# The end of a decoder-layer kernel: last second products by tile and half, second layer norm by batch-norm statistics, root table early, four stores

**Trace summary.** One profiled execution on the slowest core, in us unless ns is written; L12 is line 12 of the kernel. 1 busy time (PEld: TensorE's weight loads), 2 busy tenths in 40 slices (PEclk: granted clock), 3 DMA queues, 4 the chain that ended last, 5 costly groups with the idle time before them and its releaser, 6 DMA issues.

```text
span 1142.3 us, 16703 instructions
## 1 busy us (share of the span) xinstructions
PE 1071.0 (94%) x6268; PEld 934.5 (82%) x6268; DVE 763.1 (67%) x1808; ACT 428.5 (38%) x736; POOL 109.7 (10%) x206
## 2 busy tenths in 40 slices
PE   5998698997999999899999999998999999999994
PEld 2477586846889999899999999997888888888883
DVE  0110645315789998899999998556666666666665
ACT  0102333312224445345455554444333333333331
POOL 1000000000010003533333331000000000000000
PEclk9997555598999999899999999999999999999998
DMA  9930000006014555244443444555655555555540
GB/s 355 389 148 17 20 1 1 1 0 258 1 38 158 176 169 181 98 145 141 138 148 131 148 137 151 184 195 196 228 195 193 194 193 193 194 194 193 194 156 37
DMA packets 43567, 168.07 MB, mean 147 GB/s; under 512 B 4560, under 2 KB 5600, under 8 KB 41824
## 3 DMA queue, kind: packets, MB, share of 16 engines
q1 hardware_dynamic: 42944, 164.38, 41.4%
q0 software_dynamic: 544, 2.63, 0.6%
HBM read 165.94 MB, written 1.05 MB: 146 GB/s over the span
## 4 chain that ended last, share of the span: by engine, by line
PE 81%; DVE 14%; ACT 2%; DMA 2%; issue 1%; SPq 0%; DVEq 0%; ACTq 0%
PE ps L388 78%; DVE lo L1110 2%; PE ps L515 2%; DMA arena<-in_w_tok 2%; DVE arena L1162 1%; DVE arena L1167 1%; DVE arena L1171 1%; DVE slab L1202 1%; DVE arena L1119 1%; DVE hi L1110 1%; DVE ahl L1110 1%; ACT arena L740 1%; DVE arena L1116 1%; DVE slab L967 1%; DVE arena L1125 0%
## 5 line engine op out<-in xcount | busy, mean ns | idle before, releaser
L388 PE MATMUL ps<-x1hl,hi 128*128 128x256 f32 x2216 | 381.6, 287 | 6.6 <-DVE lo L1110 4.7
L388 PEld LDWEIGHTS ps<-x1hl,hi 128*128 128x128 f32 x2216 | 329.1, 193 | 9.2 <-DVE lo L1110 5.8
L388 PE MATMUL ps<-hi,ahl 128*128 128x512 f32 x1024 | 274.0, 389 | 3.0 <-DVE lo L1248 3.0
L388 PEld LDWEIGHTS ps<-hi,ahl 128*128 128x128 f32 x1024 | 192.2, 188 | 42.9 <-issue 3.1
L845 ACT CAST hi<-slab 128x1024 fp32r<-128x1024 f32 x128 | 134.7, 1054 | 206.7 <-PE ps L388 206.7
L388 PE MATMUL ps<-x1hl,lo 128*128 128x256 f32 x688 | 194.7, 283 | 0.0
L388 PE MATMUL ps<-arena 128*128 128x256 f32 (+6 forms) x608 | 158.5, 457 | 5.7 <-DVE arena L956 2.0
L388 PE MATMUL ps<-lo,ahl 128*128 128x512 f32 x512 | 157.7, 389 | 0.0
L1248 DVE TENSOR_TENSOR lo<-slab,hi 128x1024 fp32r<-128x1024 f32 x128 | 156.1, 1219 | 0.0
L388 PEld LDWEIGHTS ps<-arena 128*128 128x128 f32 (+2 forms) x608 | 120.3, 257 | 35.2 <-issue 18.5
L388 PEld LDWEIGHTS ps<-x1hl,lo 128*128 128x128 f32 x688 | 131.8, 192 | 0.0
(11 more groups left out here) (163 smaller groups left out, 832.0 us busy)
## 6 DMA issues: line engine op xcount, KB each, us to landing
slab<-in_pv SPq DMA_DIRECT2D x128, 512.0 KB, 3.2
slab<-in_uT SPq DMA_DIRECT2D x107, 512.0 KB, 3.3
ahl_raw<-in_uT SPq DMA_DIRECT2D x21, 512.0 KB, 3.2
arena<-in_w_tok SPq DMA_DIRECT2D x2, 2048.0 KB, 19.8
arena<-in_w_out SPq DMA_DIRECT2D x1, 4096.0 KB, 30.9
arena<-in_wqa SPq DMA_DIRECT2D x1, 4096.0 KB, 12.8
arena<-in_wqb SPq DMA_DIRECT2D x1, 4096.0 KB, 12.1
arena<-in_w_tok SPq DMA_DIRECT2D x4, 512.0 KB, 11.5
```

The lines of the kernel that those rows point to most:

```text
L388: return nc.tensor.matmul(o, lhsT, rhs, start=start, stop=stop, skip_group_check=True)
```

**Old kernel.**

- median of 3 runs: 1141.05 us (1136.62 to 1142.23)
- the profiled execution's own time: 1144.07 us
- its span, first to last instruction: 1142.3 us
- busy share of the span: PE 94%, PEld 82%, DVE 67%, ACT 38%, POOL 10%
- mean granted TensorE clock: 0.93 of full speed

**Computes.**

```python
    x = layer_norm(DEEPNORM_ALPHA * x + mix, ln1_g[layer], ln1_b[layer])
    y = peer(x, peer_w_query[layer], ...)     # sum over chosen experts of gate * gelu(x . u_e) * v_e
    x = layer_norm(DEEPNORM_ALPHA * x + y, ln2_g[layer], ln2_b[layer])

def layer_norm(x, g, b):
    xf = x.astype(jnp.float32)
    mu = jnp.mean(xf, axis=-1, keepdims=True)
    var = jnp.mean(jnp.square(xf - mu), axis=-1, keepdims=True)
    return ((xf - mu) * lax.rsqrt(var + LN_EPS) * g + b).astype(x.dtype)
```

**Patch.** Three things change, all at the end of the program.

1. The last NT = 4 chunks are taken out of the chunk loop on TensorE. Their activations are split into a buffer of their own for each chunk (`a_tail`, in a part of `arena` that is no longer read), so `a_split` does not wait for TensorE there. TensorE then runs over these four chunks three times: for both halves of tile 0, for the first half of tile 1, for its second half, with an increment of a new semaphore `pe_tail` after each.
2. The second layer norm works by halves of 512 columns, with VectorE's `bn_stats` and `bn_aggr` for mean and variance in place of the row sums and ScalarE's square. ScalarE only takes the root of the variance plus an epsilon. The centred value is multiplied by the gain while the root is taken; then it is multiplied by the reciprocal and the shift is added. The table for the root is loaded by a root whose result nobody reads, behind the cast of chunk 120.
3. Four stores of 256 KB (128 rows of 512 columns) take the place of two of 512 KB.

```diff
+        a_tail = nc.alloc_sbuf_tensor_at("a_tail", [P, NT, 2, S], F32R, offset=slab_at - 4 * (A_ALL - 2048))
+        bnst = ar(4096, T * 12).rearrange("p (t a n) -> p t a n", t=T, a=2)
+        mean2 = ar(4096 + 12 * T, T * 2).rearrange("p (t n) -> p t n", t=T)
...
             for t in range(T):
-                sp.wait_ge(y_ready, t + 1)
-                sp.dma_start(out[t * P:(t + 1) * P, :], xs[:, t, :]).then_inc(stored, 16)
-            sp.wait_ge(stored, 16 * T)
+                for half in range(2):
+                    cs = slice(half * 512, (half + 1) * 512)
+                    sp.wait_ge(y_ready, 2 * t + half + 1)
+                    sp.dma_start(out[t * P:(t + 1) * P, cs], xs[:, t, cs]).then_inc(stored, 16)
+            sp.wait_ge(stored, 32 * T)
...
-            for c in range(NK):
+            for c in range(NK - NT):
                 expert_out(c)
+            for t, halves in ((0, (0, 1)), (1, (0,)), (1, (1,))):
+                for c in range(NK - NT, NK):
+                    pe.wait_ge(v_lo, c + 1)
+                    pe.wait_ge(a_lo, c + 1)
+                    vh, vl, at_ = hi[:, c % VH, :], lo[:, v_slot(c), :], a_tail[:, c - NK + NT, :, t * P:(t + 1) * P]
+                    for m, (part, v) in enumerate(((0, vh), (0, vl), (1, vh))):
+                        for half in halves:
+                            last = mm(ps[:, 4 + 2 * t + half, :], at_[:, part, :], v[:, half * 512:(half + 1) * 512],
+                                      False, c == NK - 1 and m == 2)
+                last.then_inc(pe_tail, 1)
...
             for c in range(NK):
                 v_split(c)
-            norm(1, range(T))
+                if c == NK - 8:
+                    nc.scalar.activation(lnst[:, 0, 6:7], lnst[:, 0, 4:5], ACT.Sqrt)
+            for t in range(T):
+                act.wait_ge(var2, t + 1)
+                nc.scalar.activation(lnst[:, t, 4:5], mean2[:, t, 1:2], ACT.Sqrt, bias=lnst[:, t, 7:8]).then_inc(root2, 1)
...
-                if c >= 2:
+                if 2 <= c < NK - NT:
                     dve.wait_ge(pe_y, c - 1)
                 a = arena[:, c * S:(c + 1) * S]
-                v.tensor_copy(ahl[:, c % 2, 0, :], a).then_inc(a_hi, 1)
+                o = ahl[:, c % 2, :, :] if c < NK - NT else a_tail[:, c - NK + NT, :, :]
+                v.tensor_copy(o[:, 0, :], a).then_inc(a_hi, 1)
                 dve.wait_ge(a_hi, c + 1)
-                v.tensor_tensor(ahl[:, c % 2, 1, :], a, ahl[:, c % 2, 0, :].bitcast(F32), ALU.subtract).then_inc(a_lo, 1)
+                v.tensor_tensor(o[:, 1, :], a, o[:, 0, :].bitcast(F32), ALU.subtract).then_inc(a_lo, 1)
...
+            did(v.memset(lnst[:, :, 7:8], EPS))
             dve.wait_ge(l_ln2, 16)
-            dve.wait_ge(pe_y, NK)
-            norm(1, range(T), ln2_sb)
+            for t in range(T):
+                for half in range(2):
+                    cs = slice(half * 512, (half + 1) * 512)
+                    dve.wait_ge(pe_tail, 1 if t == 0 else 2 + half)
+                    did(v.scalar_tensor_tensor(out=xs[:, t, cs], in0=xs[:, t, cs], scalar=ALPHA,
+                                               in1=ps[:, 4 + 2 * t + half, :], op0=ALU.mult, op1=ALU.add))
+                    settle()
+                    did(v.bn_stats(bnst[:, t, half, :], xs[:, t, cs]))
+                settle()
+                v.bn_aggr(mean2[:, t, :], bnst[:, t, :, :]).then_inc(var2, 1)
+                dve.wait_ge(var2, t + 1)
+                for half in range(2):
+                    cs = slice(half * 512, (half + 1) * 512)
+                    did(v.scalar_tensor_tensor(out=xs[:, t, cs], in0=xs[:, t, cs], scalar=mean2[:, t, 0:1],
+                                               in1=ln2_sb[:, 0, cs], op0=ALU.subtract, op1=ALU.mult))
+                    if half == 0:
+                        dve.wait_ge(root2, t + 1)
+                        did(v.reciprocal(lnst[:, t, 5:6], lnst[:, t, 4:5]))
+                    settle()
+                    v.scalar_tensor_tensor(out=xs[:, t, cs], in0=xs[:, t, cs], scalar=lnst[:, t, 5:6],
+                                           in1=ln2_sb[:, 1, cs], op0=ALU.mult, op1=ALU.add).then_inc(y_ready, 1)
```

More of the change, by code:

```diff
@@ L44 @@
 GB = 4
+NT = 4
 MAGIC = 1.5 * 2 ** 23
@@ L276, in peer_layer_kernel @@
         a_hi, a_lo, pe_y = sem("a_hi"), sem("a_lo"), sem("pe_y")
+        pe_tail, var2, root2 = sem("pe_tail"), sem("var2"), sem("root2")
         y_ready, stored = sem("y_ready"), sem("stored")
```

**Effect.** The kernel now needs 0.54% less time.

The changed kernel takes 1135.09 us (median of 20 runs, 1129.97 to 1139.34), the kernel before 1141.32 us (20 runs, 1136.62 to 1145.39): a ratio of 0.9946, 95% interval 0.9936 to 0.9955. That is 6.2 us, where 6.4 was forecast. The profiled execution took 1137.25 us with a span of 1135.4, 6.9 less than the span of before.

A forecast was written before the change was run, and what follows sets the result against it. TensorE sets the pace until 1126.67 us, then a 15.63 us end remains. VectorE ending at 1133.49 plus the store gives 1135.89, 6.4 us less than 1142.30; from the 1141.05 median, 1134.7, range 1131.2 to 1138.5.

The forecast's parts named there:

- What bounds the end: After the last matmuls: TensorE's last 5.44 us hide most of tile 0, then VectorE is the bound; splitting tile 1 gains nothing.
- the seam: Start of the last four chunks: splits arrive in time with 0.3 us cover, cost nothing; rival of starvation, gain 4.6, chance 0.12.
- The list: Second norm on VectorE alone: 6.12 us per tile, bn_stats taken as 0.69, bn_aggr 0.20; VectorE ends 5.73 us earlier.
- the statistics are dear: Rival, second norm: bn_stats takes 1.22 us each, 2.1 us more in all, gain 4.3, time 1136.8; chance 0.17.
- each us beyond it delays everything by a us: Start of the last four chunks: each us of lateness beyond the 0.3 us cover delays everything behind by a us.
- The rival of the falling clock: Last 48 matmuls: clock falls to 0.50, each costs 0.2268 us more, span 2.5 us longer, time 1143.6; chance 0.02.
- The stores: End of the program: the last store is 256 KB, not 512, so its data take 0.68 us less.
- The root table: Its 1.28 us load, moved behind chunk 120's cast, fits ScalarE's round: 2.53 us inside 2.72.
- the load is not moved: Rival, tile 0's root: a load in front makes it 0.88 us later than covered, gain 5.5, time 1135.5; chance 0.07.
- The end: Last matmul at 1126.67 to end of span at 1135.89, where the span had ended at 1142.30.

The follow-up runs named there:

- half first: Changed kernel with half 0's three products before half 1's in each chunk of tile 0's pass, an increment for each half: 1133.05 us (6 runs).
- filled gap: Changed kernel plus four float32 matmuls, result unread, in the gap between the two product stages: 1131.24 us (6 runs), ratio 0.9921.

**Why the prediction was right.**

*What bounds the end.* Right. TensorE does not wait at the seam, and VectorE is the bound from tile 0 on: starting its list 0.68 us earlier shortened the end by 0.64 (half first), and taking the four sums off it as well made the end 6.54 us, as computed with TensorE as the bound again (the wait of 0.80 us before tile 1's second half). What feeds VectorE earlier than it can take it (tile 1's halves) gave nothing.

*The list.* Tile 0 starts 5.33 us before the last matmul's end, predicted 5.34; the tiles take 5.99 and 6.07, predicted 6.04 and 6.12. The unknown bn_stats takes 0.69 us, the value taken, and bn_aggr 0.21 (0.20). Taking a one-source reduction as its kin, and not the bounds, was what put the forecast on the right side of the rival "the statistics are dear". It was a judgement: that all one-pass rows go by about 1.04 ns per element is not so in the prediction's own rows, where one takes 754 ns for 1024.

*The seam.* Right, with nothing to spare. The low part of chunk 127 ends at 1119.09. Of the four matmuls from 1118.87 on, 0.2268 us apart, the third is the first of chunk 127: 1119.32, a cover of 0.2 us. Its weight load, the third of the four from 1118.64 on, starts at 1119.10, only 0.01 us behind the low part. The predicted 0.3 was reckoned back from the end of the last matmul, and a matmul takes 0.39 us at a pace of 0.2268: by starts it was 0.2 too. That so thin a cover held was in part luck. The step "each us beyond it delays everything by a us" was too low: a wait of 4.2 us cost 5.8, since the clock fell as well. The rival of the falling clock was a real mechanism that needs a gap, as the prediction said.

*The stores.* 0.69, predicted 0.68.

*The root table.* The sum was right since it counted nothing for it, but the rival "the load is not moved" was wrong in its mechanism: without the early root the load is not late by 0.88 us but hidden. The trace of the kernel before could have told it, at its first layer norm, which I did not read:

```profile
247.18 1.28 ACT L765 ACT_TABLE_LOAD   x1
247.19 0.15 DVE L1081 TENSOR_SCALAR lnst<-lnst 128x1 f32<-128x1 f32 x1 [1.22 <-ACT arena L761]
...
248.47 0.20 ACT L765 ACTIVATE lnst<-lnst 128x1 f32<-128x1 f32 x1
```

The load starts 0.01 us before VectorE begins the variance (L1081) that the root waits for. In the changed kernel nothing occupies ScalarE ahead of that point. The root's own 0.29 us, not 0.20, did not matter under the centring of 0.75.

*The end.* 9.12 us, predicted 1135.89 - 1126.67 = 9.22. The time is 1135.09 us, predicted 1134.7. The time fell by 6.2 us where the end fell by 6.5; the difference is within the interval of the ratio (5.1 to 7.3 us).

**What to carry to other kernels.**

When a last stage on one engine is followed by an epilogue on another, reorder the last pieces so that whole parts of the result are finished early, and make the epilogue a list that waits for nobody: here the order gave 3.8 us of the end by itself, the new norm with its stores 1.0, together 6.5. Then ask which engine is the bound of the new end: here cutting tile 1 into halves fed an engine that was busy anyway, while finishing tile 0's first half earlier and moving one addition per element from VectorE into an accumulation that TensorE does in an idle gap gave 2.6 us more of the end. In the two traces read for it, the table load ran as soon as ScalarE was free, before the data of its root were there; a root placed early to pull the load forward gained nothing.

**What the runs showed of the hardware that was not expected.**

Behind the gap of 3.0 us between the two product stages TensorE's granted clock has different levels in different traces. By stretch, the kernel before and the changed kernel, each with the 3.1 us behind its gap:

```profile
778.20:781.30 3.10, 3.05 (x14) 2.56 (x15) 1.76 (x4) 1.29 (x2) 0.00 (x0) 1.00 1.02 403
```

```profile
776.40:779.50 3.10, 3.09 (x7) 2.46 (x8) 1.67 (x3) 1.25 (x2) 0.00 (x0) 0.50 1.00 375
```

In the first it stayed at 1.00, in the second it was 0.50, behind an idle stretch of 2.96 us in both. Of the eleven traces with the empty gap ten have 0.50 behind it, and only that of the kernel before has 1.00; the three traces with the filled gap have 1.00. The stage then took 1126.65 - 778.25 = 348.40 us in the kernel before, 1126.28 - 776.41 = 349.87 in the changed kernel, and 351.33 in the changed kernel's second profile. So up to 2.9 us between two traces come from this one place, 1.5 us of them between two executions of the same kernel, and a comparison of two traces has to set this apart from the change. What decides the level in a given execution stays open, and so does how often the kernel before, with its one trace, keeps 1.00 there.
